# Block 1's attention probabilities: the multiplication by the reciprocal sums moves from VectorE to ScalarE

## The diff under test

The two multiplications of each unit (columns 0 to 127 and 128 to 383 of the probabilities, each with its own reciprocal) leave VectorE's list. VectorE's `probs` becomes `inverse_sums`, which takes the reciprocals and signals them. ScalarE waits for that signal at the head of each unit, ahead of the high half of the chunk, and does the two multiplications with a scaled copy. The later signal counts of VectorE are set so that the second block's are unchanged. Nothing else moves.

```diff
+            def scaled_probs(i, p):
+
+                wait("r_ready")
+                for q, (lo_, hi_) in enumerate(((0, P), (P, 3 * P))):
+                    a(act.activation(p[:, i, lo_:hi_], p[:, i, lo_:hi_], ACT.Copy, scale=small[:, 14 + 2 * i + q:15 + 2 * i + q]),
+                      "probs_ready" if q else None)
...
             for i in range(UNITS):
+                scaled_probs(i % 2, pA)
                 if i < len(todoA):
                     name, j = todoA[i]
                     split(groups[name][1][j] + LEAD)
...
-            def probs(u, p):
+            def inverse_sums(u):
 
                 i = u % 2
                 wait("exp_done", 2)
                 r = small[:, 14 + 2 * i:16 + 2 * i]
-                link(dve.reciprocal(r, small[:, 6 + 2 * i:8 + 2 * i]))
-                v(dve.tensor_scalar(p[:, i, 0:P], p[:, i, 0:P], r[:, 0:1], None, ALU.mult))
-                v(dve.tensor_scalar(p[:, i, P:3 * P], p[:, i, P:3 * P], r[:, 1:2], None, ALU.mult), "probs_ready")
+                link(dve.reciprocal(r, small[:, 6 + 2 * i:8 + 2 * i]), "r_ready")
...
             for i in range(UNITS):
-                probs(i, pA)
+                inverse_sums(i)
                 if i == 0:
                     gate_rows()
...
+                if i == 0:
+                    v.n("probs_ready", UNITS)
```

## The computation

```python
def moba_attention(q, k, v):          # 8 heads of 64, S = 256: one causal block of keys
    ...
    s_own = jnp.einsum('bhqd,bhkd->bhqk', qc, k_own) * scale
    s_own = jnp.where(kpos[None, :] <= qpos[:, None], s_own, -jnp.inf)
    p = jax.nn.softmax(jnp.concatenate([s_sel, s_own], axis=-1).astype(jnp.float32), axis=-1)
    ...
def hybrid_layer(x, positions, ...):  # block 1
    hdn = rms_norm(x, g_mix_pre)
    proj = hdn @ w_in
    ...
    att = moba_attention(q_a, k_a, v_a)
    hm = mlstm_chunkwise(q_m, k_m, v_m, ig, lf)
    ...
    x = x + rms_norm(mixed @ w_out, g_mix_post)
    u = rms_norm(x, g_mlp_pre) @ w_up
    ...
```

## Where the time went without the edit

| | before |
|---|---|
| median of the timed runs | 1064.49 us |
| the profiled execution's own time | 1063.77 us |
| its span in the profile | 1061.6 us |
| TensorE matmul busy | 1025.3 us (97%) |
| VectorE busy | 832.0 us (78%) |
| ScalarE busy | 526.6 us (50%) |
| granted TensorE clock, mean of the span | 0.995 |
| from 50 to 110 us: VectorE, ScalarE busy | 50.69 us, 30.45 us of 60 |

### One profiled run, no edit

How to read it: one execution, slowest core, us unless ns; L and a number is a source line. 1 busy time by engine, 2 the same in 40 slices (tenths; PEclk the granted TensorE clock), 3 DMA queues, 4 the chain that set the end, 5 groups by cost and what they waited for, 6 DMA issues and landing times.

```text
span 1061.6 us, 19237 instructions
## 1 busy us (share of the span) xinstructions
PE 1025.3 (97%) x8174; PEld 982.6 (93%) x8174; DVE 832.0 (78%) x1117; ACT 526.6 (50%) x625; POOL 29.8 (3%) x54
## 2 busy tenths in 40 slices
PE   7989899999999998999999999999999999999998
PEld 6778799999998998889999999999889899999997
DVE  5878699988785899978899997879998676555552
ACT  6555665554434544464644443464455455444441
POOL 5100000000000010000000000000000000000000
PEclk9999999999999999999999999999999999999999
DMA  8557348888893454418599998846442475656551
GB/s 281 170 200 251 124 179 303 287 291 298 301 368 122 160 187 141 159 48 309 191 366 353 339 345 312 299 141 221 155 147 80 143 253 177 195 187 198 178 179 40
DMA packets 137474, 230.37 MB, mean 217 GB/s; under 512 B 7108, under 2 KB 60716, under 8 KB 137390
## 3 DMA queue, kind: packets, MB, share of 16 engines
q1 hardware_dynamic: 135060, 227.05, 62.6%
q0 software_dynamic: 1408, 0.79, 0.5%
q10 hardware_dynamic: 921, 1.32, 0.4%
HBM read 227.29 MB, written 1.06 MB: 215 GB/s over the span
## 4 chain that ended last, share of the span: by engine, by line
PE 67%; DVE 23%; ACT 5%; DMA 2%; issue 1%; SPq 0%; ACTq 0%; DVEq 0%
PE mm L438 65%; DVE lo L1309 8%; DVE cacc L1399 6%; ACT hi L853 1%; DVE sB L1415 1%; DMA raw<-in_w_out_dram 1%; DVE qk L1434 1%; DVE ada_acc L1325 1%; DMA swap<-qk 1%; DVE hf L1432 1%; DVE qk L1433 1%; DMA raw<-in_w_in_dram 1%; DVE sA L1415 0%; DVE pB L1837 0%; ACT pA L932 0%
## 5 line engine op out<-in xcount | busy, mean ns | idle before, releaser
L438 PE MATMUL mm<-act_hi,hi 128*128 128x256 f32 x1760 | 486.9, 281 | 4.7 <-ACT act_hi L921 2.3
L438 PE MATMUL mm<-act_hi,lo 128*128 128x256 f32 x1760 | 482.1, 278 | 0.0
L438 PE MATMUL mm<-act_lo,hi 128*128 128x256 f32 x1760 | 465.2, 278 | 0.0
L1309 DVE TENSOR_TENSOR lo<-raw,hi 128x2048 fp32r<-128x2048 f32 (+1 forms) x159 | 359.6, 2265 | 118.9 <-ACT hi L853 114.4
L853 ACT ACTIVATE hi<-raw 128x2048 fp32r<-128x2048 f32 (+1 forms) x159 | 300.6, 1894 | 238.0 <-PE mm L438 189.7
L438 PEld LDWEIGHTS mm<-act_hi,hi 128*128 128x128 f32 x1760 | 332.0, 189 | 10.8 <-issue 7.3
L438 PEld LDWEIGHTS mm<-act_hi,lo 128*128 128x128 f32 x1760 | 331.9, 189 | 0.3
L438 PEld LDWEIGHTS mm<-act_lo,hi 128*128 128x128 f32 x1760 | 321.8, 189 | 0.0
L438 PE MATMUL mm<-u_hi,hi 128*128 128x256 f32 x608 | 169.7, 279 | 0.0
L438 PE MATMUL mm<-u_lo,hi 128*128 128x256 f32 x608 | 169.1, 278 | 0.0
L438 PE MATMUL mm<-u_hi,lo 128*128 128x256 f32 x608 | 169.1, 278 | 0.0
(11 more groups left out here) (285 smaller groups left out, 879.8 us busy)
## 6 DMA issues: line engine op xcount, KB each, us to landing
ada_raw<-in_ada_w_dram SPq DMA_DIRECT2D x128, 384.0 KB, 5.3
raw<-in_w_ffn_in_dram SPq DMA_DIRECT2D x88, 512.0 KB, 5.0
raw<-in_w_in_dram SPq DMA_DIRECT2D x39, 1024.0 KB, 5.0
raw<-in_w_ffn_out_dram SPq DMA_DIRECT2D x20, 1024.0 KB, 5.5
raw<-in_w_up_dram SPq DMA_DIRECT2D x16, 1024.0 KB, 5.8
raw<-in_w_down_dram SPq DMA_DIRECT2D x16, 1024.0 KB, 7.2
raw<-in_w_out_dram SPq DMA_DIRECT2D x12, 1024.0 KB, 6.4
raw<-in_w_in_dram SPq DMA_DIRECT2D x16, 512.0 KB, 4.8
```

Of the source, the lines that this page charges most:

```text
L438: ins = pe.matmul(o, w[:, kk, fs], a[:, k, :], start=(k == 0 and i == 0 and f % 2 == 0), stop=(ends and i == len(pairs) - 1), skip_group_c ...
L1309: v(dve.tensor_tensor(lo[:, c % RING, 0:nk, :], raw[:, c % RING, 0:nk, :], hi[:, c % RING, 0:nk, :].bitcast(F32), ALU.subtract), "lo_done")
```

## A guess before measuring

The prediction took the chain of waits over VectorE and ScalarE in block 1's attention as the bound. Losses of 2.1, 0.1, 0.5, 0.5, 0.5 and about 0.3 us made 4.0 us of added chain; forecast 1068.2 us, range 1064 to 1072 us.

## Measured

The edit cost 0.59% of the run time.

The changed kernel took 1070.35 us (median of 11 runs, 1064.35 to 1076.26) against 1065.87 us for the kernel before (11 runs, 1058.8 to 1073.15). The ratio is 1.0059, with a 95% interval of 1.0032 to 1.0085: slower by 0.3 to 0.9%. The two medians lie 4.48 us apart; the ratio, on 1065.87 us, is 6.3 us.

A forecast was written before the change was run, and what follows sets the result against it.

The forecast's parts named there:

- the size of the added chain: Over the eight units of block 1's attention, the change was to add 4.0 us to the chain of waits.
- Four units, in which VectorE's own list came last before: First, third, fourth and sixth attention units: high half becomes last, losing 0.5, 0.1, 0.5 and 0.5 us.
- The three units in which the high half was last already: Units with low halves at 68.28, 88.86 and 102.85 us: all 0.71 us lost in each, 2.1 us together.
- The last unit: End of block 1's attention units: the turn waits for ScalarE instead of VectorE, about 0.3 us lost.
- the chain runs over VectorE and ScalarE here: Block 1's eight attention units: waits run low half, maximum, exponentials, next low half, though TensorE is busy 97%.
- 0.71 us for the two copies: ScalarE ahead of the high half: copies of 0.49 and 0.40 us, overlapping a little, counted as 0.71 us.
- the high half would become last in every unit with a low half: Attention units where VectorE's list came last: high half becomes last, losing time although VectorE is relieved of 0.47 us.
- nothing beyond the units adds or gives back: After the last turn: TensorE, idle 3.5 us ahead of it, passes the delay on and gives nothing back.
- 95% for "within 1%": Whole kernel: chance 0.95 of a time within 1% of before.
- The way out that would have ended at 1063 us: ScalarE slack outside three units, VectorE's 0.47 us counts in four, something later absorbs 2.1 us; no separate chance.

## Looking back

### Why the prediction was right in direction and mechanism, and too low in its sum

- **The main cause.** The change costs time because the two scaled copies stand ahead of the high half on ScalarE's list, and the low half on VectorE waits for that high half. With two copies of the same sizes ahead of the high half whose result nobody reads, and VectorE's own multiplications kept, the kernel was slower by a ratio of 1.0042 (1.0027 to 1.0057), and the way from the low half ahead of the eight attention units to the last turn (the stretch) grew from 57.85 us to 61.72 us. The change itself grew it to 62.22 us. With the same copies moved behind the high half it was 57.66 us, and the kernel's ratio to before 0.999 (0.998 to 0.9999). The mean granted clock of the stretch was 1.00 before, and 0.94 both after the change and with the copies behind, so the clock is not the cause.
- **The step that failed: the size of the added chain.** The forecast added 4.0 us, unit by unit; the stretch grew by 4.37 us. Four units, in which VectorE's own list came last before (the first, third, fourth and sixth), were counted at 0.5, 0.1, 0.5 and 0.5 us and measured 0.58, 0.17, 0.52 and 0.58 us. These terms let the low half start when the high half ends. In the traces it starts about 0.1 us later: high half at 74.29 us, lasting 1.90 us, low half at 76.29 us. With that step the third unit comes to 0.2 us and the first and the sixth to 0.6 us; the fourth would too, and its 0.52 us stays nearer the forecast. The three units in which the high half was last already were counted at 2.1 us in sum and measured 2.22 us. Most of the excess is in the seventh, 0.81 us for 0.71 us: the reciprocals come at 103.88 us, and the copies start at 104.07 us, 0.11 us after ScalarE's previous work made way (the turned copy started at 103.59 us and passes on after 0.37 us). With the copies that nobody reads, which wait for no reciprocals, that unit was 0.12 us shorter. This small wait is the part of the hand-over that the forecast left out. The last unit was counted at 0.3 us and measured 0.30 us.
- **That the chain runs over VectorE and ScalarE here, though TensorE is busy 97% of the span: right.** The lengthening reached the last turn in full. TensorE was idle ahead of it before (3.50 us) and after (4.61 us). From that turn to TensorE's run behind the last low half of block 1's mixing, 28.43 us passed before (109.24 to 137.67) and 28.20 us after (113.47 to 141.67), so 0.23 us came back.
- **0.71 us for the two copies, from the exponentials' spacing: right.** They took 0.69 to 0.71 us from the first start to the high half's start. The Trainium skill ("ScalarE: Activation LUTs", section "What ACT_TABLE_LOAD costs") puts an activation at 186 ns and 0.833 ns for each column, about 93 ns more for each operand that is one number per partition, and an overlap of about 93 ns with the next. That gives, as an estimate, 386 and 492 ns for one, and 0.69 us for the pair. This trace agrees: 396 and 496 ns.
- **That the high half would become last in every unit with a low half, and VectorE's freed 0.47 us be worth nothing: right.** VectorE waited for the high half in three of seven units before (3.0 us in sum) and in all seven after (9.9 us).
- **1068.2 us: 2.2 us too low.** The kernel before, taken at 1064.49 us from three runs, had a median of 1065.87 us over eleven: 1.4 us of the miss is that base. Besides, 1064.49 us and 4.0 us are 1068.5 us, and the text rounded the sum down by 0.3 us. The added chain was 0.4 us short.
- **That nothing beyond the units adds or gives back: open.** Measured as a ratio the change cost 1.0059, which is 6.3 us; the medians lie 4.48 us apart. A second set of runs of the same change gave 1.0043 (1.0028 to 1.0058), which is 4.6 us on 1065.70 us, close to the stretch's 4.37 us. Whether the 1.9 us between 6.3 us and the stretch are more than spread is not shown.
- **95% for "within 1%": it came true, at 0.59%.** But the whole interval of the ratio, 1.0032 to 1.0085, lies above 1, so this is a loss and not an absence of change.
- **The way out that would have ended at 1063 us** (slack on ScalarE's list, so that VectorE's relief counts) did not occur with the copies ahead of the high half. It is close to what happened when they were put behind it: the high half kept its time, and two units let VectorE's relief through, the third by 0.44 us and the sixth by 0.10 us.

The first pair of profiles differed by 5.9 us in span and thus by about 1.5 us more than the stretch. This is not shown to be a second cost: two profiles of the unchanged kernel had the same stretch within 0.01 us and differed by 8 us behind it, and with the copies behind the high half the kernel was not slower than before.

### What to carry to other kernels

Ask of a moved operation not which engine is idler on average, but what stands behind it on the new engine's list in that stage. ScalarE was busy 30 of 60 us here, and yet 0.7 us ahead of the operation that the next engine waits for cost 0.5 to 0.8 us in six of the eight units; behind that operation it was free. Measure a difference of half a per cent by the distance of two marks inside the trace around the changed stage, as it repeats within 0.1 us where the whole time spreads by several.

### What the runs showed of the hardware

- The same multiplication in place, with a factor per partition, took 286 and 347 ns on VectorE and 396 and 496 ns on ScalarE for 128 and 256 columns. As a pair, from first start to what follows, it was 0.47 us against 0.69 us. The Trainium skill ("ScalarE: Activation LUTs", section "Rules for kernel authors") advises VectorE for a plain multiplication, with a speed that it gives for bf16. By cost this trace agrees in fp32, but the place on the list mattered more than the 0.22 us.
- I had not expected that the first turn could come 4 us later at no cost: 9.92 us into the stretch with the copies behind the high half (50.56 to 60.48 us) against 5.89 us before (51.39 to 57.28 us). TensorE idled 5.74 us ahead of it, is 97% busy over the span, and still the stretch ended 0.19 us earlier than before.
